# Expert weights loaded as whole matrices: 16 KB runs per partition and three groups of four slots per round

## The diff under test

A slot now holds one whole matrix of one expert, 2 MB in one DMA. Partition p gets the 8 consecutive rows 8p to 8p + 7 of w1 or w3 (or the 4 rows 4p to 4p + 3 of w2), which is one run of 16 KB. There are eight slots in two groups of four (the buffers of the first eight stages, in the same order), and a round is three groups: w1 of four experts, w3, w2. `mring_free` counts groups, SP waits for the group before the last one, and PE waits for all four slots of a group before its first matmul. The loop bodies hold two rounds, so that a group's slots are constants.

With the rows spread this way, step c of the contraction takes features 8p + c. So everything that meets these weights is permuted alike: `xn` is written with its columns regrouped, the router's weights are loaded with `(p c)`, shift, scale and norm weight of this normalisation are laid out by `p c` (`pcol`, three small loads on POOL's queue, and another form of `mod2_out` for q = 6 to 9), and `hA` is transposed with a step of 4.

On DVE, the one-hot matrices of the next round (`select`) and the decrement of `rQ` move from the end of the round to the time between `hA` and `ye`; the first `select` stands ahead of the loop.

```diff
-MRING = 6
-MSLOT = (0, 1, 4, 5, 2, 3)
-FIRST = (0, 1, 2, 3, 6, 4, 5, 7)
-STAGES = 12
+GROUPS = 3
+PAIRS, ALL_PAIRS = MAIN // 2, ROUNDS // 2
...
+        def mslot(q):
+            if q in (0, 1):
+                return ring[:, q * 4096:(q + 1) * 4096]
+            if q in (5, 6):
+                return ring[:, (q - 3) * 4096:(q - 2) * 4096]
+            if q == 7:
+                return flex[:]
+            return arena[:, (8192, 12288, 4096)[q - 2]:(8192, 12288, 4096)[q - 2] + 4096]
+
+        def group_of(half, g):
+            n = GROUPS * half + g
+            return [4 * (n % 2) + e for e in range(ITEMS)], n // 2
+
+        def landed(k, fill):
+            return k * (16 * GROUPS) + 16 * (fill + 1)
...
+            def load(half, g, e, expert):
+                slots, _ = group_of(half, g)
+                q = slots[e]
+                w = (w1, w3, w2)[g][bass.ds(expert, 1)] if not isinstance(expert, int) else (w1, w3, w2)[g][expert:expert + 1]
+                src = w.rearrange("o (p r) n -> p (o r n)", p=P)
+                sp.dma_start(mslot(q), src).then_inc(mring_in[q], 16)
...
-            for s in range(STAGES):
-                if s < len(FIRST):
-                    for sem_, value in first[s]:
+            for g in range(2):
+                for e in range(ITEMS):
+                    for sem_, value in first[4 * g + e]:
                         sp.wait_ge(sem_, value)
-                else:
-                    sp.wait_ge(mring_free, s - len(FIRST) + 1)
-                stage(0, s, range(ITEMS))
-            with sp.Fori(1, MAIN) as it:
-                for s in range(STAGES):
-                    sp.wait_ge(mring_free, it * STAGES + (s - MRING + 1))
-                    stage(it, s, [it * ITEMS + e for e in range(ITEMS)])
+                    load(0, g, e, e)
+            for n in range(2, 2 * GROUPS):
+                sp.wait_ge(mring_free, n - 1)
+                for e in range(ITEMS):
+                    load(n // GROUPS, n % GROUPS, e, ITEMS * (n // GROUPS) + e)
+            def pair(k, ex):
+                for n in range(2 * GROUPS):
+                    sp.wait_ge(mring_free, k * (2 * GROUPS) + (n - 1))
+                    for e in range(ITEMS):
+                        load(n // GROUPS, n % GROUPS, e, ex[ITEMS * (n // GROUPS) + e])
+            with sp.Fori(1, PAIRS) as k:
+                pair(k, [k * (2 * ITEMS) + e for e in range(2 * ITEMS)])
...
                 pe.wait_ge(mod2_sum, q + 1)
                 if q in (4, 5, 10, 11):
                     mm = pe.matmul(ps[:, 7, :], cc(C_ONE), mod2p[:], start=True, stop=True)
+                elif 6 <= q < 10:
+                    lo = 64 * (q % 2)
+                    for c in range(DC):
+                        mm = pe.matmul(ps[lo:lo + 64, 7, c:c + 1], mod2p[:, c::DC], cst[:, C_ONE:C_ONE + 1],
+                                       start=True, stop=True)
...
-                    pe.wait_ge(ld_small, 16 * 8)
+                    pe.wait_ge(ld_small, 16 * 11)
...
-                for s in range(8):
-                    q, landed = place(it, s)
-                    pe.wait_ge(mring_in[q], landed)
-                    wv = mringv(q).rearrange("p (e r n) -> p e r n", e=4, r=2)
-                    for r in range(2):
-                        c = 2 * (s // 2) + r
+                for g in range(2):
+                    slots, fill = group_of(half, g)
+                    for q in slots:
+                        pe.wait_ge(mring_in[q], landed(k, fill))
+                    for c in range(DC):
                         for e in range(ITEMS):
-                            mm = pe.matmul(ps[32 * e:32 * e + 32, s % 2, :], xe3[:, c, 32 * e:32 * e + 32],
-                                           wv[:, e, r, :], start=c == 0, stop=c == DC - 1, skip_group_check=True)
+                            mm = pe.matmul(ps[32 * e:32 * e + 32, g, :], xe3[:, c, 32 * e:32 * e + 32],
+                                           mslot(slots[e])[:, c * W5:(c + 1) * W5], start=c == 0, stop=c == DC - 1,
+                                           skip_group_check=True)
                     mm.then_inc(mring_free, 1)
...
-                    mm = pe.transpose(ps[:, 6, j * P:(j + 1) * P], hA[:, j * P:(j + 1) * P], IDN)
+                    mm = pe.transpose(ps[:, 6, j * P:(j + 1) * P], hA[:, j::4], IDN)
...
-                for s in range(8, STAGES):
-                    q, landed = place(it, s)
-                    pe.wait_ge(mring_in[q], landed)
-                    wv = mringv(q).rearrange("p (e n) -> p e n", e=4)
+                slots, fill = group_of(half, 2)
+                for q in slots:
+                    pe.wait_ge(mring_in[q], landed(k, fill))
+                for j in range(4):
                     for n in range(2):
                         for e in range(ITEMS):
-                            mm = pe.matmul(ps[32 * e:32 * e + 32, 2 + n, :], actT3[:, s - 8, 32 * e:32 * e + 32],
-                                           wv[:, e, n * W5:(n + 1) * W5], start=s == 8, stop=s == STAGES - 1,
+                            o = j * D + n * W5
+                            mm = pe.matmul(ps[32 * e:32 * e + 32, 2 + n, :], actT3[:, j, 32 * e:32 * e + 32],
+                                           mslot(slots[e])[:, o:o + W5], start=j == 0, stop=j == 3,
                                            skip_group_check=True)
-                    mm.then_inc(mring_free, 1)
+                mm.then_inc(mring_free, 1)
...
-            round_(0)
-            with pe.Fori(1, MAIN) as it:
-                round_(it)
+            with pe.Fori(0, PAIRS) as k:
+                for half in range(2):
+                    round_(k, half)
...
-                act.wait_ge(mring_free, it * STAGES + 8)
+                act.wait_ge(mring_free, it * GROUPS + 1)
                 act.activation(hE, ps[:, 0, :], ACT.Exp, scale=-1.0).then_inc(m_e, 1)
...
-                dve.tensor_scalar(xn3[:, i, :], x3[:, i, :], r, None, ALU.mult).then_inc(xn_done, 1)
+                dve.tensor_scalar(xn3[:, i, :].rearrange("p (c q) -> p c q", c=DC),
+                                  x3[:, i, :].rearrange("p (q c) -> p c q", c=DC), r, None,
+                                  ALU.mult).then_inc(xn_done, 1)
...
+                dve.wait_ge(mring_free, it * GROUPS + 2)
                 dve.tensor_tensor(hA, hE, ps[:, 1, :], ALU.mult).then_inc(m_a, 1)
-                dve.wait_ge(mring_free, it * STAGES + STAGES)
+                link_(dve.tensor_scalar(rQ[:, 0:4], rQ[:, 0:4], float(-P), None, ALU.add))
+                dve.wait_ge(m_wsel, it + 1)
+                select(link_)
+                dve.wait_ge(mring_free, it * GROUPS + 3)
                 dve.tensor_tensor(ye, ps[:, 2:4, :].rearrange("p a b -> p (a b)"), grow[:, 2 * D:3 * D],
                                   ALU.mult).then_inc(m_ye, 1)
...
-                link_(dve.tensor_scalar(rQ[:, 0:4], rQ[:, 0:4], float(-P), None, ALU.add))
...
+            for o, a in ((0, t["b_ada_2"][0:1, 3 * D:4 * D]), (DC, t["b_ada_2"][0:1, 4 * D:5 * D]),
+                         (2 * DC, t["norm2_w_2"])):
+                pool.dma_start(pcol[:, o:o + DC], a.rearrange("o (p c) -> p (o c)", p=P)).then_inc(ld_small, 16)
```

More of the change, by code:

```diff
@@ L123, in build @@
         w2c = sb("w2c", 2 * 2 * HD)
+        pcol = sb("pcol", 3 * DC)
         rbx = sb("rbx", 8)
@@ L186, in ringv @@
             return ring[:, s * 4096:(s + 1) * 4096]
[L188 to L200, removed]
+        def mslot(q):
[11 more added lines that the diff above has]
+            return k * (16 * GROUPS) + 16 * (fill + 1)
         ring_in = [sem(f"ring_in{s}") for s in range(RING)]
-        mring_in = [sem(f"mring_in{s}") for s in range(MRING + 2)]
+        mring_in = [sem(f"mring_in{s}") for s in range(2 * ITEMS)]
         mring_free = sem("mring_free")
@@ L385, in _ @@
             with sp.If(n_over > 0):
-                with sp.Fori(MAIN, ROUNDS) as it:
-                    ex = [sp.value_load(ids[0:1, bass.ds((it - MAIN) * ITEMS + e, 1)], min_val=0, max_val=NE - 1)
-                          for e in range(ITEMS)]
-                    for s in range(STAGES):
-                        sp.wait_ge(mring_free, it * STAGES + (s - MRING + 1))
-                        stage(it, s, ex)
+                with sp.Fori(PAIRS, ALL_PAIRS) as k:
+                    pair(k, [sp.value_load(ids[0:1, bass.ds((k - PAIRS) * (2 * ITEMS) + e, 1)], min_val=0, max_val=NE - 1)
+                             for e in range(2 * ITEMS)])
                 sp.wait_ge(m_cbf, ROUNDS)
@@ L864, in _, with round_ @@
             pe.wait_ge(ids_ok, 1)
-            def round_(it):
+            def round_(k, half):
+                it = k * 2 + half
                 pe.wait_ge(m_sel, it + 1)
@@ L911, in round_ @@
                 pe.wait_ge(m_cbf, it + 1)
-            round_(0)
-            with pe.Fori(1, MAIN) as it:
-                round_(it)
+            with pe.Fori(0, PAIRS) as k:
+                for half in range(2):
+                    round_(k, half)
```

(5 more changed lines are left out.)

54 lines of the change are left out of this document (24 added, 30 removed).

## What the kernel has to compute

```python
mod = silu(c_2) @ w_ada_2 + b_ada_2                    # 6 x 1024 numbers
sh1, sc1, g1, sh2, sc2, g2 = split(mod, 6)
...
h2 = rms_norm(x, norm2_w_2) * (1 + sc2) + sh2
x = x + g2 * hier_moe(h2)

def hier_moe(xt):                                      # 256 tokens, 64 experts in 8 groups
    g_prob = softmax(xt @ w_group + b_group)           # the best group of 8 ...
    e_in = (xt @ w_expert + b_expert)[that group]      # ... and the 2 best experts in it
    weights = g_top_p * softmax over those 2
    for each expert e, for the tokens xb sent to it:
        y = (silu(xb @ w1[e]) * (xb @ w3[e])) @ w2[e]  # 1024x512, 1024x512, 512x1024
    return the sum over the 2 experts of weight * y
```

## Where the time went without the edit

| | |
|---|---|
| median of 3 runs | 1592.59 us (1591.81 to 1593.53) |
| span of the profiled execution | 1591.5 us |
| PE busy | 1140.2 us, 72% of the span |
| DVE busy | 502.7 us, 32% |
| ACT busy | 169.4 us, 11% |
| moved by the DMA engines | 505.98 MB, 318 GB/s over the span |

### Profiler output for the unedited kernel

How to read it: one execution, slowest core, us unless ns; L and a number is a source line. 1 busy time by engine, 2 the same in 40 slices (tenths; PEclk the granted TensorE clock), 3 DMA queues, 4 the chain that set the end, 5 groups by cost and what they waited for, 6 DMA issues and landing times.

```text
span 1591.5 us, 15920 instructions
## 1 busy us (share of the span) xinstructions
PE 1140.2 (72%) x5773; PEld 521.3 (33%) x5773; DVE 502.7 (32%) x1090; ACT 169.4 (11%) x412; POOL 51.8 (3%) x79
## 2 busy tenths in 40 slices
PE   4999999998999857575565665666656557666565
PEld 2858555444455443121221221212212212122121
DVE  2245476541565453122221231221312312213122
ACT  1143211021322110000000000000000000000000
POOL 3000110001010000000000000000000000000000
PEclk8999999999999868886887878877877878678687
DMA  9945555666443539999999999999999999999996
GB/s 344 371 174 184 201 195 211 218 103 233 172 159 109 209 111 397 396 389 399 391 394 399 387 399 396 390 399 391 395 399 387 399 395 390 399 390 395 399 387 264
DMA packets 226950, 505.98 MB, mean 318 GB/s; under 512 B 14246, under 2 KB 19630, under 8 KB 226788
## 3 DMA queue, kind: packets, MB, share of 16 engines
q1 hardware_dynamic: 223600, 496.26, 83.6%
q0 software_dynamic: 3248, 9.26, 2.6%
q10 hardware_dynamic: 68, 0.02, 0.0%
HBM read 502.27 MB, written 3.21 MB: 318 GB/s over the span
## 4 chain that ended last, share of the span: by engine, by line
SPq 39%; PE 34%; DMA 13%; DVE 7%; issue 4%; ACT 2%; DVEq 0%
SPq L365 39%; PE ps L474 14%; DMA ring<-in_w_dram 7%; PE ps L465 4%; DMA arena<-in_w_dram 3%; PE ps L901 3%; PE ps L886 3%; DMA ring<-in_w_in_dram 2%; DVE arena L1711 1%; DVE arena L1284 1%; DVE mod2p L1333 1%; PE ps L694 1%; PE ps L871 1%; DMA x_sb<-in_x_dram 1%; PE ps L430 1%
## 5 line engine op out<-in xcount | busy, mean ns | idle before, releaser
L886 PE MATMUL ps<-ring,arena 128*32 128x512 f32 x1504 | 204.9, 690 | 98.8 <-DMA ring<-in_w_dram 75.6
L474 PE MATMUL ps<-ring,flex 128*128 128x512 f32 (+1 forms) x576 | 256.5, 601 | 6.3 <-DMA ring<-in_w_in_dram 5.9
L886 PE MATMUL ps<-arena 128*32 128x512 f32 x528 | 95.4, 863 | 84.8 <-DMA arena<-in_w_dram 84.8
L1710 DVE TENSOR_SCALAR arena<-arena 128x512 f32<-128x512 f32 x16 | 6.8, 427 | 472.1 <-ACT arena L1193 472.1
L474 PEld LDWEIGHTS ps<-ring,flex 128*128 128x128 f32 x576 | 110.8, 196 | 132.8 <-issue 123.8
L886 PEld LDWEIGHTS ps<-ring,arena 128*32 128x32 f32 x1504 | 47.3, 119 | 246.6 <-DMA ring<-in_w_dram 129.0
L871 PE MATMUL ps<-U,xn 128*128 128x128 f32 x512 | 78.4, 326 | 39.5 <-DVE U L1692 39.5
L901 PE MATMUL ps<-ring,arena 128*32 128x512 f32 x512 | 97.6, 933 | 11.9 <-ACT arena L1195 11.9
L871 PEld LDWEIGHTS ps<-U,xn 128*128 128x128 f32 x512 | 75.4, 238 | 52.1 <-DVE U L1692 48.1
L1715 DVE TENSOR_TENSOR arena<-ps,grow 128x1024 f32<-128x1024 f32 x16 | 19.6, 1224 | 215.3 <-PE ps L901 215.3
L892 PE MATMUL ps<-cst,arena 128*128 128x128 f32 x64 | 17.8, 434 | 96.2 <-DVE arena L1713 96.2
(11 more groups left out here) (351 smaller groups left out, 1016.3 us busy)
## 6 DMA issues: line engine op xcount, KB each, us to landing
ring<-in_w_dram SPq DMA_DIRECT2D x504, 512.0 KB, 11.1
arena<-in_w_dram SPq DMA_DIRECT2D x260, 512.0 KB, 12.4
ring<-in_w_ada_dram SPq DMA_DIRECT2D x18, 2048.0 KB, 9.3
ring<-in_w_in_dram SPq DMA_DIRECT2D x17, 2048.0 KB, 11.3
ring<-in_w_out_dram SPq DMA_DIRECT2D x4, 2048.0 KB, 9.3
bias_dram<-arena POOLq DMA_DIRECT2D x1, 2112.0 KB, 46.3
ring<-in_w_o_sb_dram SPq DMA_DIRECT2D x1, 2048.0 KB, 13.9
ring<-in_w_o_fox_dram SPq DMA_DIRECT2D x1, 2048.0 KB, 7.4
```

Of the source, the lines that this page charges most:

```text
L474: mm = pe.matmul(ps[:, b, 0:n], lhs3[:, c, i * P:(i + 1) * P], rhs[:, c, :], start=c == 0, stop=c == kc_ - 1)
L886: mm = pe.matmul(ps[32 * e:32 * e + 32, s % 2, :], xe3[:, c, 32 * e:32 * e + 32], wv[:, e, r, :], start=c == 0, stop=c == DC - 1, skip_gro ...
```

## Timing with the edit

The edit saved 3.3% of the run time.

The changed kernel takes 1540.1 us (median; 1538.3 to 1540.6) beside 1593.1 us of the kernel before on the same chip: a ratio of 0.9665, with a 95% interval of 0.9654 to 0.9676. The forecast was 1536, with a range of 1520 to 1568. The profiled execution has a span of 1538.0 us, 53.5 less than before.

The account below looks back on a forecast made before the run. The pace of the weight transfers was taken to bound 62% of the span. Stream -75.6, opening +5.3, tail +8.3 and ahead of the rounds +5.4 sum to -56.6 us: 1536 us from 1592.59, range 1520 to 1568.

Parts of the forecast that it names:

- The stream: Weight transfers of the rounds: 184 slots at 4.904 us through fewer packets, -75.6 us (from -89 to -43.5).
- The upper bound of 5.08: Upper end of the slot time in us, carried on from transfers that ran alone; gives a stream of -43.5 us.
- the gain ends at 4 KB: Rival for the stream: runs longer than 4 KB gain nothing, 5.124 us a slot, 1576 us; chance 0.06.
- the new pattern is slow: Rival for the stream: reading 16 KB further per partition is slower, 368 GB/s, 1682 us; chance 0.04.
- Opening and tail: Ends of the stream: SP's first issue waits for a whole group, +5.3 us; PE's work after the last landing, +8.3.
- the moved `select`: DVE inside a round: it leaves the gap between rounds; covered by the transfers, that is worth 0.
- The dry queue: Rival in the rounds: buffers come free too late, 1662 us if PE is slow throughout; 5.2 us to spare; chance 0.06.
- Ahead of the rounds: Work before the rounds: `mod2_out` strings +4.0, strided `xn` +0.6, `pcol` loads +0.8; together +5.4 us (1 to 12).
- The length of the strings: `mod2_out` for q = 6 to 9 on PE: 16 records of 64 columns replace 8 of 128, +1.0 us four times.
- The strided scaling of `xn`: Ahead of the rounds: reading in steps of 8 elements, 1.3 us an instruction against 753 ns, +0.6 us.
- the `pcol` loads: Three small loads on POOL's queue: issue costs nothing, their 384 short packets in a busy opening +0.8 us.

Follow-up runs that it names:

- the middle point at 8 KB: Changed kernel with 8 KB runs in place of 16 KB for all three matrices: 1554.3 us, 0.9756 of before.
- the short runs in the new structure: Changed kernel, same 2 MB transfers and groups of four, but w1 and w3 in 2 KB runs and w2 in 4 KB: 1617.7 us, 1.0144 of before.
- the quarters: Changed kernel with the w2 groups of the first and last round loaded as four transfers of 4 KB runs a slot: 1530.2 us, 0.9601 of before.
- the tripled w1: Changed kernel with PE doing every w1 group's matmuls three times from the third round on: 1622.2 us, 1.0181 of before.

## Looking back

### Why the prediction was right, and which term was not

**The stream** was right in size and in cause. 9.2 ns a packet gave 4.904 us a slot; 4.893 was measured, and the middle point at 8 KB lies on the same line. The upper bound of 5.08, from transfers that ran alone, was rightly not taken: rows from a full queue price a full queue. That the gain is the runs' and not the larger transfers' was only argued; the short runs in the new structure show it. The rivals that the gain ends at 4 KB (1576 us) and that the new pattern is slow (1682) fall with the same numbers. The Trainium skill's HBM Reference, Specifications, gives about 425 GB/s for a core that streams alone; the 428.6 measured agrees within 1%.

**Opening and tail** were right in kind, +12.0 together where 13.6 were charged, and the quarters take most of it back: 10.9 us at the ends in the profiled run, before what they cost. The Trainium skill's Perfetto Trace Analysis, DMA Optimizations, says that split transfers may let work start sooner where DMA engines idle; the quarters agree, at the two ends. Inside the rounds nothing of the moved `select` shows in the time, as forecast: the landings stay evenly spaced.

**The dry queue** was rightly given little weight, but its margin was mis-sized: 5.2 us by the prediction, 10.9 by the trace before any start-up, 7 to 8 with the 2.6 to 3.8 us of starting up that the tripled w1 leaves. The chain was taken as 30.3 us and is 28.2.

**Ahead of the rounds** is the mis-sized term: +5.4, measured +12.0. The length of the strings was right (4.0; 4.1 measured). The strided scaling of `xn` takes 1144 ns in place of 753, 0.4 more and not 0.55. What the term lacked is 6.25 us of PE at a lower clock behind the strings. It is no accident of one run: in eight other runs with the same code ahead of the rounds the four windows show the same 0.76, 0.87, 1.00 and 0.91, and the rounds begin at 603.67 to 605.94. That the strings are its cause is shown from both sides. Without the string of q = 6 (and the wait before it) the window behind it stands at 1.00. With strings of 7.74 us the last window falls to 0.74, with strings of 1.92 us it stands at 1.00. The time follows: from the end of the last string to the gate row PE takes 23.5 us behind a string of 1.02 us or of 1.92, 25.2 behind 2.05 or 3.94, and 27.1 behind 7.74. How deep a fall a string of a given length brings is not settled: of four equal ones of 2.05 us one brought none, and 3.94 us brought no more than 2.05. Whether the stride has a part in it is untested, since the strings of 1.92 us are also those that read neighbouring columns.

The 2.1 us lost before the first string are not the strings'. Most of it seems to go with the clock from 40 to 60 us, 0.69 in that run and 0.67 to 0.91 in runs whose code is the same up to there: where it was 0.83, 0.87 and 0.91 the first string began at 196.07, 196.72 and 196.03 in place of 197.73, and in the kernel before, with 0.89, at 195.63. Why that clock differs from run to run is not shown. The last 0.4 stays open; no run tests the 0.8 that the prediction charged for the `pcol` loads.

### What to carry to other kernels

Where a stream of weights bounds the time, give one partition the longest run that the matrix has, by permuting the contraction; price it from two stages of the same trace with different packet counts, and check that each transfer still spreads over all partitions. Then look at the two ends of the stream, where a coarse unit is waited for whole and can be cut finer at little cost. And price a string of tiny matmuls by its length and by the granted clock of the windows behind it.

### What the runs showed of the hardware that was not expected

A transfer into 32 or 64 neighbouring partitions ran at 213 GB/s, one into every fourth partition at 428, with the same bytes, runs and DMA share. Weights read with a stride of 8 elements took 246 ns for 128 columns where neighbouring ones took about 120 to 128, and the same stride made DVE's sum of 512 columns take 1144 ns in place of 753. A string of matmuls with one moving column was followed by a lower granted clock for later, wide matmuls, in the kernel before as well (0.84 behind its first string of 1.02 us, 1.00 there in the kernel that has no such string), but not behind every one (1.00 behind the other three of that kernel).
